# A trunk kernel on one core: the state-space rounds written out, the opening and closing in pieces, and jobs in a new order

### What is the reference?

```
for layer in (0, 1):
    hn = rmsnorm(h, ln_mix[layer])
    h = h + (mamba2(hn) if layer == 0 else attention(hn, keys_and_values(h)))
    h = h + square(relu(rmsnorm(h, ln_mlp[layer]) @ w1[layer])) @ w2[layer]
    h = h + sigmoid(rmsnorm(h, ple_norm[layer]) @ w_gate[layer]) * (p[layer] @ w_proj[layer])

def mamba2(hn):                      # 8 groups of 8 heads of 64, state 128
    z, xbc, dt = split(hn @ w_in)    # 4096, 4096 + 2 * 1024, 64 columns
    x, b, c = split(silu(conv4(xbc) + bias))
    y = ssd_scan(x * dt, dt * a, b, c) + d * x
    return rmsnorm_by_group(y * silu(z)) @ w_out
```

### What does the change do?

The loop over six groups is written out in the programs of all engines. The 32 output blocks are dealt out anew: 4, 4, 3, 3, 3 and 3 blocks to the six rounds and 12 to a tail of three pieces, with two slots for the split y and accumulators that alternate accordingly. In the first convolutions the Silu and two of the taps move into slots of the following unit. In the opening x's first block is loaded, transposed, scaled and split by halves, x's later blocks are loaded among the weight chunks, transposes of the other blocks stand between the first products, and the hi*hi products no longer wait for the low parts; 19 transposes of the identity run ahead. The projection's products take the banks A or B, M, B or A, M. Transposes wait for the scaling that reads their bank (tm) in place of the split after it (act). Two half chunks move from the third quad to the place ahead of the first one, and a few splits in the attention change places. In the closing the products of the last two chunks are ordered by token tile, and each token tile has its own sigmoid, product, sum and store; the final stores are issued by SyncE in place of GpSimd.

```diff
+LAST_PIECES = (0, 0, 512), (1, 0, 512)
+BLOCKS = (4, 4, 3, 3, 3, 3)
+X_PAIR, Z_PAIR = "BBABAB", "AABABA"
+
+
+def out_blocks(r):
+
+    first = sum(BLOCKS[:r])
+    start = "AB".index(X_PAIR[r]) + BLOCKS[r] + 1
+    return [(first + m, "BA"[(start + m) % 2]) for m in range(BLOCKS[r])]
+
+
+OUT_ROUNDS = [out_blocks(r) for r in range(GROUPS - 2)]
+OUT_TAIL = [[(sum(BLOCKS) + 4 * m + n, "BA"[n % 2]) for n in range(NB)] for m in range(3)]
...
-            first_chunk(0)
             sp.dma_start(vrows[0:ln_mix.shape[0] * KT, 0], ln_mix.rearrange("l (a b) -> (l a) b", b=P))\
                 .then_inc(S["mix"], 16)
-            sp.wait_ge(s_x[1], 16)
-            first_chunk(1)
-            first_chunk(2)
-            sp.wait_ge(s_x[NB - 1], 16)
-            for k in range(3, KT // 2):
+            for k in range(KT // 2):
                 first_chunk(k)
+                if k in (2, 4):
+                    blk = k // 2 + 1
+                    sp.dma_start(h[:, :, c512(512 * blk)], x_in[:, :, c512(512 * blk)]).then_inc(s_x[blk], 16)
...
-            with w.rounds(GROUPS - 2, SSD_ROUND) as i:
-                rows4(out_w, i * 4)
-                unit(in_w, bass.ds(i * GW + (COL_X + 2 * GW), 512))
-                unit(in_w, bass.ds(i * GW + (COL_Z + 2 * GW), 512))
-            for g in range(GROUPS - 2, GROUPS):
-                rows4(out_w, 4 * g)
+            for r, blocks in enumerate(OUT_ROUNDS):
+                out_blocks_in(blocks)
...
+            o = out[0].rearrange("(t p) n -> p t n", p=P)
+            done = HADDS - NB
+            for n in range(NB - 1):
+                sp.wait_ge(S["hadd"], done + n)
+                sp.dma_start(o[:, :, c512(512 * n)], h[:, :, c512(512 * n)]).then_inc(S["outd"], 16)
+            for n, (t, a, b) in enumerate(LAST_PIECES):
+                cols = slice(D - 512 + a, D - 512 + b)
+                sp.wait_ge(S["hadd"], done + NB - 1 + n)
+                sp.dma_start(o[:, t, cols], h[:, t, cols]).then_inc(S["outd"], 16)
+            sp.wait_ge(S["outd"], 16 * (NB + 1))
...
-            unit({0: [first_hi(0), x_sums(0)], 1: [first_hi(1), x_sums(1), first_hi(2)], 2: [first_hi(3), x_sums(2)],
-                  3: [x_sums(3)], 7: [rope_sines]})
+            def half_hi(m):
+                return act_hi(xa[0][:, 2 * m:2 * m + 2], tmp[:, 2 * m:2 * m + 2])
+
+            unit({0: [half_hi(0)], 1: [half_hi(1), x_sums(0)], 2: [first_hi(1), x_sums(1)], 3: [first_hi(2)],
+                  4: [x_sums(2), first_hi(3)], 5: [x_sums(3)], 7: [rope_sines]})
...
-                    jobs = {2: [take_narrow(dt_t, None, 0)], 3: jobs[3], 5: [softplus], 6: jobs[5], 7: jobs[7]}
+                    late_silu = jobs[7]
+                    jobs = {2: [take_narrow(dt_t, None, 0)], 3: jobs[3], 5: [softplus], 6: jobs[5]}
+                if n == 1:
+                    jobs[2] = late_silu
...
-            unit({3: [gate_z, decays], 4: [cb_between]})
-            unit({0: [y_sums], 3: [rows_out("B", True)], 5: [act_hi(tiles(ya, 0))], 6: [conv_first(gcv)],
-                  7: [conv_silu(xs_t)]})
-            with w.rounds(GROUPS - 2, SSD_ROUND):
-                unit({3: [gate_z], 6: [decays]})
-                unit({0: [cb_between], 7: [y_sums]})
-                unit({3: [act_hi(tiles(ya, 0))], 4: [rows_out("B", True)], 6: [conv_first(gcv)],
-                      7: [conv_silu(xs_t)]})
-            unit({3: [gate_z, decays], 4: [cb_between]})
-            w.skip("hadd", 4)
-            y_free = lambda before: act.wait_ge(S["used"], before)
-            unit({0: [y_sums], 2: [y_free, act_hi(tiles(ya, 0))],
-                  7: [sums(1, 0), act_hi(tiles(xa, 0))]})
+            unit({3: [gate_z("A"), decays], 4: [cb_between]})
+            unit({0: [y_sums], 3: [rows_out("B", True)], 5: [act_hi(tiles(ya, 0))], 6: [conv_first(gcv)]})
+            for r in range(GROUPS - 2):
+                z_before = ("A" + Z_PAIR)[r]
+                if BLOCKS[r] == 4:
+                    unit({1: [conv_silu(xs_t)] if r == 0 else [], 3: [gate_z(z_before)], 6: [decays]})
+                    unit({0: [cb_between], 7: [y_sums]})
+                    unit({3: [act_hi(tiles(ya, (r + 1) % 2))], 4: [rows_out(X_PAIR[r], True)], 6: [conv_first(gcv)],
+                          7: [conv_silu(xs_t)]})
+                else:
+                    unit({0: [] if r == 2 else [conv_silu(xs_t)], 3: [gate_z(z_before)]}, halves=6)
+                    unit({0: [decays], 2: [cb_between]})
+                    unit({0: [y_sums], 3: [act_hi(tiles(ya, (r + 1) % 2))], 4: [rows_out(X_PAIR[r], True)],
+                          7: [conv_first(gcv)]})
+            unit({0: [conv_silu(xs_t)], 3: [gate_z("A")], 6: [decays]})
+            unit({0: [cb_between], 5: [y_sums]})
+            w.skip("hadd", 4 * (GROUPS - 1))
+            unit({0: [act_hi(tiles(ya, 1))], 7: [sums(1, 0), act_hi(tiles(xa, 0))]})
...
-                    return take(lambda t: prj[:, t, c512(512 * j)], pp[j % 2], "pj", late=j + 1)
+                    return take(lambda t: prj[:, t, c512(512 * j)], (pp[0], "M", pp[1], "M")[j], "pj", late=j + 1)
...
-                    gate(3)(w.k["G"])
+                    act.wait_ge(S["hadd"], w.at("hadd", w.tick("hadd") + 1))
+                    for m, (t, a, b) in enumerate(LAST_PIECES):
+                        act.wait_ge(S["fin"], m + 1)
+                        act.activation(r_sb[:, t, a:b], acc[pp[1]][t][:, a:b], ACT.Sigmoid, scale=rstd[:, n, t:t + 1])\
+                            .then_inc(S["gs"], 1)
...
             take_c(lambda t: kr_tm[:, t], None, 4)(start)
+            splits(1)
             act_hi(tiles(xa, 1))()
-            splits(1)
             q_first(0, "A", 3)
-            splits(2)
+            splits(1)
             q_second(0, "B", 5)
             splits(1)
             q_squares(0)
+            splits(1)
             act.wait_ge(S["Tkr"], 1)
...
+                    dve.wait_ge(S["act"], w.now("act"))
...
+            def half_gain(m):
+                on("Th")
+                g = vt[:, V_MIX + 2 * m:V_MIX + 2 * m + 2]
+                signal(dve.tensor_tensor(tmp[:, 2 * m:2 * m + 2], first_psum[0][m],
+                                         g.unsqueeze(2).to_broadcast([P, 2, TOK]), ALU.mult), "tm")
+
+            def half_lo(m):
+                cut = slice(2 * m, 2 * m + 2)
+                lo((xa[0][:, cut], xa[1][:, cut]), tmp[:, cut])()
...
+            half_gain(0)
+            unit({0: [blocks((half_lo, 0), (half_gain, 1))], 1: [blocks((half_lo, 1), (first_gain, 1))],
+                  2: [blocks((first_lo, 1), (first_gain, 2))], 3: [blocks((first_lo, 2))],
+                  4: [blocks((first_gain, 3))], 5: [blocks((first_lo, 3)), other_rows], 6: [rope_angles]})
             rest()
             for n in range(4):
-                jobs = {6: [conv_taps(static[:, :, 4 * n:4 * n + 4], (1, 2, 3))]}
+                taps = static[:, :, 4 * n:4 * n + 4]
+                jobs = {6: [conv_taps(taps, (1, 2, 3))]}
                 if n == 0:
-                    jobs = {3: [dt_row], 5: [dt_log], 7: jobs[6]}
+                    late_taps = [conv_taps(taps, (2,))], [conv_taps(taps, (3,))]
+                    jobs = {3: [dt_row], 5: [dt_log], 7: [conv_taps(taps, (1,))]}
                 if n == 1:
+                    jobs[0], jobs[1] = late_taps
                     jobs[2] = [dt_sums]
                 unit(jobs)
             unit({6: [conv_taps(gcv, (1, 2, 3))]})
             unit({0: [parameters, exponents], 3: [x_dt], 6: [decay_cb]})
-            unit({0: [y_gate], 2: [y_norm], 5: [y_gain, y_lo], 7: [conv_taps(gcv, (1, 2, 3))]})
-            with w.rounds(GROUPS - 2, SSD_ROUND):
-                unit({2: [parameters, exponents], 5: [add("B", 0, 2)], 6: [x_dt], 7: [add("A", 1, 4)]})
-                unit({1: [before_out(add("B", 2, 6))], 2: [decay_cb],
-                      3: [before_out(add("A", 3, 8))], 5: [y_gate]})
-                unit({0: [y_norm], 2: [y_gain], 3: [y_lo], 7: [conv_taps(gcv, (1, 2, 3))]})
-            unit({0: [parameters, x_dt], 1: [exponents], 4: [decay_cb], 5: [add("B", 0, 2)],
-                  7: [add("A", 1, 4), y_gate]})
-            unit({0: [y_norm], 1: [before_out(add("B", 2, 6))],
-                  2: [y_gain, y_lo, before_out(add("A", 3, 8))],
-                  5: [add("B", 0, 2)], 7: [gain(V_MLP), add("A", 1, 4)]})
+            unit({0: [y_gate], 2: [y_norm], 5: [y_gain, y_lo(0)], 7: [conv_taps(gcv, (1,))]})
+            for r, blocks in enumerate(OUT_ROUNDS):
+                adds = [add(pair, u % NB, 2 * m + 2) for m, (u, pair) in enumerate(blocks)]
+                if len(blocks) == 4:
+                    late = {0: [conv_taps(gcv, (2,))], 1: [conv_taps(gcv, (3,))]} if r == 0 else {}
+                    unit({**late, 2: [parameters, exponents], 5: [adds[0]], 6: [x_dt], 7: [adds[1]]})
+                    unit({1: [before_out(adds[2])], 2: [decay_cb], 3: [before_out(adds[3])], 5: [y_gate]})
```

(221 more changed lines are left out.)

32 lines of the change are left out of this document (16 added, 16 removed).

### What does the profiler show before the change?

One profiled execution on the slowest core, in us unless ns is written; L12 is line 12 of the kernel. 1 busy time (PEld: TensorE's weight loads), 2 busy tenths in 40 slices (PEclk: granted clock), 3 DMA queues, 4 the chain that ended last, 5 costly groups with the idle time before them and its releaser, 6 DMA issues.

```text
span 2629.4 us, 32614 instructions
## 1 busy us (share of the span) xinstructions
PE 2592.4 (99%) x12891; PEld 2186.5 (83%) x12891; DVE 1613.0 (61%) x1862; ACT 1264.7 (48%) x1517; POOL 91.9 (3%) x211
## 2 busy tenths in 40 slices
PE   8999999999899999999999999999999999999998
PEld 7888888888788888888888888888888888888886
DVE  6677777776855565555565566666555555555554
ACT  5554455545444344443445556655434434444453
POOL 1010000000000000000000002100000000000000
PEclk9999999999999999999999999999999999999999
DMA  7665566555566666666665654445666666666653
GB/s 238 185 195 179 178 198 186 183 181 179 152 185 192 193 190 194 190 187 194 189 192 180 190 169 130 138 151 173 188 197 188 192 193 190 191 192 188 190 181 120
DMA packets 251853, 479.86 MB, mean 182 GB/s; under 512 B 20024, under 2 KB 22832, under 8 KB 251728
## 3 DMA queue, kind: packets, MB, share of 16 engines
q1 hardware_dynamic: 246704, 464.76, 58.5%
q0 software_dynamic: 3232, 10.67, 1.3%
q10 hardware_dynamic: 1792, 2.69, 0.3%
HBM read 475.90 MB, written 2.16 MB: 182 GB/s over the span
## 4 chain that ended last, share of the span: by engine, by line
PE 94%; DVE 2%; issue 2%; ACT 1%; POOL 0%; DMA 0%; ACTq 0%; SPq 0%; POOLq 0%; DVEq 0%
PE acc_b L1653 11%; PE acc_b L1655 10%; PE acc_b L1654 10%; PE acc_a L1653 10%; PE acc_a L1655 10%; PE acc_a L1654 10%; PE tp L1847 5%; PE acc_a L1847 4%; PE acc_b L1847 4%; PE mid L1847 4%; PE acc_a L1853 2%; PE tp L1853 2%; PE mid L1853 2%; PE acc_b L1853 2%; PE tp L1700 2%
## 5 line engine op out<-in xcount | busy, mean ns | idle before, releaser
L1095 DVE TENSOR_TENSOR w_lo<-raw,w_hi 128x1024 fp32r<-128x1024 f32 x874 | 1061.4, 1220 | 908.3 <-ACT w_hi L589 907.9
L589 ACT ACTIVATE w_hi<-raw 128x1024 fp32r<-128x1024 f32 x874 | 918.1, 1055 | 1145.7 <-PE acc_b L1655 423.7
L1653 PE MATMUL acc_b<-w_hi,ya_hi 128*128 128x512 f32 x736 | 290.4, 395 | 6.3 <-DVE ya_lo L1124 3.2
L1653 PE MATMUL acc_a<-w_hi,ya_hi 128*128 128x512 f32 x736 | 289.4, 393 | 0.7 <-DVE w_lo L1095 0.7
L1654 PE MATMUL acc_b<-w_lo,ya_hi 128*128 128x512 f32 x736 | 287.2, 390 | 0.0
L1655 PE MATMUL acc_b<-w_hi,ya_lo 128*128 128x512 f32 x736 | 287.2, 390 | 0.0
L1655 PE MATMUL acc_a<-w_hi,ya_lo 128*128 128x512 f32 x736 | 286.7, 389 | 0.0
L1654 PE MATMUL acc_a<-w_lo,ya_hi 128*128 128x512 f32 x736 | 286.5, 389 | 0.0
L1653 PE MATMUL acc_b<-w_hi,xa 128*128 128x512 f32 (+1 forms) x512 | 203.1, 397 | 4.3 <-DVE w_lo L1095 2.6
L1653 PE MATMUL acc_a<-w_hi,xa 128*128 128x512 f32 x512 | 203.1, 397 | 0.6 <-DVE w_lo L1095 0.6
L1655 PE MATMUL acc_a<-w_hi,xa 128*128 128x512 f32 x512 | 199.7, 390 | 0.0
(11 more groups left out here) (290 smaller groups left out, 3354.9 us busy)
## 6 DMA issues: line engine op xcount, KB each, us to landing
raw<-in_mlp_w SPq DMA_DIRECT2D x512, 512.0 KB, 4.0
raw<-in_ssm_in_w SPq DMA_DIRECT2D x161, 512.0 KB, 4.4
raw<-in_ssm_out_w SPq DMA_DIRECT2D x64, 512.0 KB, 4.6
raw<-in_ple_gate_w SPq DMA_DIRECT2D x64, 512.0 KB, 4.1
raw<-in_mla_out_w SPq DMA_DIRECT2D x32, 512.0 KB, 3.9
scratch<-cumulative POOLq DMA_DIRECT2D x16, 512.0 KB, 6.4
raw<-in_ple_proj_w SPq DMA_DIRECT2D x8, 512.0 KB, 3.6
raw<-in_w_dq SPq DMA_DIRECT2D x8, 512.0 KB, 3.9
```

Of the source, the lines that this page charges most:

```text
L589: act.activation(w_hi[:, g % SPL, :, 0:cols], raw[:, g % RAW, :, 0:cols], ACT.Copy)\
L1095: dve.tensor_tensor(w_lo[:, g % SPL, :, 0:cols], raw[:, g % RAW, :, 0:cols], w_hi[:, g % SPL, :, 0:cols].bitcast(F32), ALU.subtract).then_ ...
L1653: pe.matmul(dst, xh, wh, start=first and k == 0, stop=False)
```

### What were the times without the change?

| | |
|---|---|
| time, median of 3 runs | 2630.93 us (2629.0 to 2631.03) |
| profiled execution: time, span | 2631.02 us, 2629.4 us |
| busy: TensorE, VectorE, ScalarE, GpSimd | 2592.4, 1613.0, 1264.7, 91.9 us |
| mean granted TensorE clock | 0.997 |
| HBM traffic | 479.86 MB, 182 GB/s |
| chain that ended last | TensorE 94%, VectorE 2%, issue 2%, ScalarE 1% |
| TensorE waits for h (VectorE, line 1143) ahead of the projection's products | 1.1 us, twice |

### Faster or slower?

The kernel now needs 1.1% less time.

The changed kernel takes 2602.18 us (median of 4 runs, 2602.0 to 2602.72) against 2630.91 us. The ratio is 0.9891, with a 95% interval of 0.988 to 0.9903: 28.7 us faster. The forecast was 2610 us with a range from 2603 us. The profiled execution's span went from 2629.4 to 2600.5 us, 28.9 us less.

The account below looks back on a forecast made before the run. TensorE, busy 2592.4 of 2629.4 us, was taken to set the time, so only its idle time and lowered clock could be won. Terms 2.5 + 3 + 5 + 2 + 4 + 4 = 20.5 us gave 2610 us, range 2603 to 2620.

Parts of the forecast that it names:

- the end of the state-space stage: TensorE idle 3.5 us, nearly all for ya_lo, at clock 0.96; twelve-block tail and second ya slot win 5 us.
- The closing: Kernel's end, TensorE idle 11 of last 20 us: half-width sigmoid, product and sum 1.8 us, SyncE store about 2.2; 4 us.
- an estimate for SyncE as the issuing engine: Within the closing: issuing the store from SyncE saves about 2.2 us of the 6.2 us after GpSimd's last store issue.
- The opening: First weight product, at 13.46 us, can start about 3.5 us earlier by halves; transposes fall into the stream; 2.5 us taken.
- waits for the low weights in the first convolutions: Waits for w_lo cost 5.8 us at four places; spreading the convolution's taps and its Silu should save 3 us.
- projection banks: Product banks: two waits of 1.1 us for h, 2 us to win.
- the attention: First quad: 3.7 us idle, 1.8 us of clock; two more half chunks ahead of the 3.1 us wait win 4 us.
- The feared loss: Three-block rounds: if each of six gained w_lo waits of 4 us, 24 us return, time 2634 us; slower, chance 0.04.

### Why was the prediction right in its cause and too small?

The forecast was that TensorE bounds the kernel, that only its standing still and its lower clock can be won, and that the change removes some 20.5 us of that: 2610 us. The kernel took 2602.18 us, 28.7 us less than before. The main cause is that TensorE's time out of work fell from 37.0 to 10.7 us; the other 2.6 us by which the profiled span is shorter are busy time, with the same products at a granted clock of 1.000 in place of 0.997. VectorE and ScalarE are busy for the same time within half a microsecond. Where single parts of the change were undone (the dealing of the output blocks, the engine of the final stores, the shorter wait of the transposes, the run-in), their waits or slow products came back. For the first convolutions, the projections and the attention nothing was undone; there the gain is read from the two traces alone. So the direction and the mechanism were right, and the sum was 8.2 us too small; the time lies 0.8 us below the stated range.

- **The step that failed is the end of the state-space stage, the largest term: 5 us forecast, 7.9 us measured.** The forecast took 5 us for the 3.5 us gap while the last group's y is made, the shorter waits around it and the clock. The waits alone were more: 3.2, 1.6, 0.7 and 0.3 us, 5.8 us together, and none is left. The lower clock behind the longest wait takes most of the rest: with useless transposes put into that wait in the kernel before, and the wait as long as ever, the stretch became 1.6 us shorter. With the output blocks dealt out as before and the rest as changed, the kernel took 2611.3 us, this stage 9.9 us more (478.1 against 468.2 us), and the waits came back, 5.6 us together. Writing out the loop was not it: a round of four blocks takes 73.56 us in the loop and 73.74 us written out.
- **The closing: 4 us forecast, 5.4 us measured.** Working the last block by token tile gave 1.7 us between the last product and the last sum (3.9 us before, 2.2 us after; 1.8 us forecast). The time behind the last sum fell from 6.48 to 2.74 us. For this the forecast had 2.2 us, an estimate for SyncE as the issuing engine that no row showed. With GpSimd issuing the same pieces the kernel took 2605.97 us and this time was 5.98 us, so the engine is worth 3.24 us. Some 2.7 us of that are the instruction with which GpSimd closes its program; it runs behind the last landing when GpSimd issues the last store, and was over 84 us ahead of the end when SyncE did. The Trainium skill, on its page "DMA: Bandwidth & Descriptors" in the section "Specifications", gives about 1 us to the first byte for the software path and about 0.6 us for the hardware path; by that, as an estimate, the change of path alone is worth 0.4 us. This case's trace is near it: the store lands 2.6 us after GpSimd issues it and 2.3 us after SyncE does.
- **The opening: 2.5 us forecast, 3.9 us measured.** The first product started 5.5 us earlier, not 3.5 us. The forecast read the chain from the transposed blocks on and passed over TensorE's longest wait of all, 7.5 us for the norm weights. Their load now goes out ahead of the first weight chunk, and TensorE transposes them at 4.9 us in place of 7.5 us. Of the 5.5 us, 1.6 us were given back by the end of the opening, where the transposes of two blocks now stand among the products. The forecast also gave the 19 run-in transposes no part. Without them the kernel took 2603.80 us, and the first eight products ran at the spacing of the lower clock and cost 1.6 us more.
- **The first MLP: nothing forecast, 1.6 us measured.** A transpose there no longer waits for a whole split but for the scaling that reads its bank. With that wait put back alone the kernel took 2604.45 us and the MLP 1.6 us longer (712.3 us against 710.7 us). The trace of the kernel before had the row, 1.2 us in two waits, and the sum passed over it.
- **The rest came out near the forecast:** waits for the low weights in the first convolutions 3 us forecast and 3.6 us measured, projection banks 2 and 2.7 us, the attention 4 and 3.7 us.
- **The feared loss did not come.** The forecast put it at 4 us of new waits for low weights in each of six shorter rounds, 24 us; only four rounds are shorter. A round of three blocks takes 68.15 us, just two chunks of 2.72 us less than the full one.

The mis-sized terms were nearly all too small, for three reasons: of TensorE's waits only some were added, the store was sized by an estimate and not by a row, and the lower clock was counted only in part at the state-space stage and not at all in the opening.

### What carries over to other kernels?

Where one engine is busy for 99% of the span, list every one of its waits, stage by stage, and add them all: at one stage here the waits alone came to more than the whole term of the forecast, and another stage with 1.2 us of waits had no term. Keep back independent products for the place where the last link of a chain leaves the main engine with nothing to do, rather than spending them in rounds that are full anyway. If a gap of some microseconds can't be closed, useless matrix work in it can still pay: 28 transposes each in two gaps made the kernel before 2.9 us faster. And look at what each engine still does behind its last job: here GpSimd's closing instruction cost 2.7 us only while GpSimd had the last store to issue.

### What did the runs show of the hardware?

A gap of TensorE can cost a second time, at the lower clock behind it, and not always equally. In the kernel before, products ran 0.23 us apart for 1.5 us after the 3.2 us gap, and then 0.43 us apart for 3.4 us: 14 products in 4.9 us. In the run with the old dealing the granted clock fell within the same gap (3.1 us; the mean over its last microsecond was 0.58), and the products behind it were 0.43 us apart from the first, at a granted clock of 0.50 (1.2 of 2.4 GHz): 14 products in 6.1 us. So nearly the same wait cost 1.2 us more in one kernel than in another. The Trainium skill, on its page "TensorE: Matmul & The Clock Gate" in the section "Wait — 56ns, not 53.3ns?", gives 426.7 and 215.7 ns from start to start for 512 columns at the two rates; this case's trace agrees with the first and shows 227 ns for the second with float32 operands.

In all seven runs GpSimd closes its program with an instruction of 2.6 to 3.0 us. When GpSimd issues the last store, this instruction comes behind the store's landing, and the kernel ends 3.2 us later than with the same store from SyncE, though both land within 2.3 to 2.6 us of their issue by the record.
